# A decoder block's three projection stages: weights loaded and split in quarters of a group, and the second tile turned between the first tile's products

### Which function is being tuned?

```python
def reference(x, norm1_g, w_in, ..., w_out, norm2_g, w_router, ..., normf_g):
    h = x
    for layer in range(DEPTH):                       # DEPTH = 1
        xn = _rmsnorm(h, norm1_g[layer])
        proj = jnp.einsum('bsd,de->bse', xn, w_in[layer])        # 1024 x 2560
        a_u, a_v, q, k, v = jnp.split(proj, cuts, axis=-1)       # 512 columns each
        a_out = _spatial_gating(a_u, a_v, ...)                   # gelu, layer norm, 128x128 mixing
        a_out = _rmsnorm(a_out.reshape(b, s, A_WIDTH), a_out_g[layer])
        q = _apply_rope(q, cos, sin); k = _apply_rope(k, cos, sin)
        b_out = _dilated_mixture(q, k, v)                        # three branches, softmax over them
        b_out = _rmsnorm(b_out, b_out_g[layer])
        mixed = jnp.concatenate([a_out, b_out], axis=-1)
        h = h + jnp.einsum('bse,ed->bsd', mixed, w_out[layer])   # 1024 x 1024
        hn = _rmsnorm(h, norm2_g[layer])
        h = h + _moe(hn, w_router[layer], ...)                   # top 4 of 32 experts
    return _rmsnorm(h, normf_g)
```

### What does the change do?

Each group's weights are loaded, copied and subtracted in four quarters of 128x1024 instead of at once, and a quarter of the third group's load waits only for the same quarter of the raw buffer. ScalarE and VectorE take two quarters of the first group, then the first tile's x, then the rest. TensorE waits for a quarter at a time, and turns tile 1 after tile 0's first product instead of before it. In mixing the order of the loads, of the weight splits and of the first two tiles' coefficients is changed as well. A small activation on the gains loads ScalarE's table ahead of time.

```diff
+CHUNKS = 4
+KC = KD // CHUNKS
...
     def load_weights(self, sp, first=0, last=None):
         for n in range(first, len(self.groups) if last is None else last):
             c0 = self.groups[n]
-            if n >= 2:
-                sp.wait_ge(self.w_lo, n - 1)
-            sp.dma_start(self.raw[n % 2][:], self.w_dram[:, c0:c0 + W].rearrange("(k p) n -> p k n", p=P)
-                         ).then_inc(self.raw_in[n], 16)
+            for c in range(CHUNKS):
+                if n >= 2:
+                    sp.wait_ge(self.w_lo, CHUNKS * (n - 2) + c + 1)
+                sp.dma_start(self.raw[n % 2][:, c * KC:(c + 1) * KC, :],
+                             self.w_dram[c * KC * P:(c + 1) * KC * P, c0:c0 + W].rearrange("(k p) n -> p k n", p=P)
+                             ).then_inc(self.raw_in[n][c], 16)
+    def warm(self, act, func):
+        act.wait_ge(self.g_in, 16)
+        self.nc.scalar.activation(self.warmed[:], self.g[:], func)
+    def weights_hi(self, act, n, chunks=range(CHUNKS)):
+        for c in chunks:
+            act.wait_ge(self.raw_in[n][c], 16)
+            part = slice(c * KC, (c + 1) * KC)
+            self.nc.scalar.copy(self.w[n][:, 0, part, :], self.raw[n % 2][:, part, :]).then_inc(self.w_hi, 1)
+    def weights_lo(self, dve, n, chunks=range(CHUNKS)):
+        for c in chunks:
+            dve.wait_ge(self.w_hi, CHUNKS * n + c + 1)
+            part = slice(c * KC, (c + 1) * KC)
+            self.nc.vector.tensor_tensor(self.w[n][:, 1, part, :], self.raw[n % 2][:, part, :],
+                                         self.w[n][:, 0, part, :].bitcast(F32), ALU.subtract).then_inc(self.w_lo, 1)
     def gemm(self, pe, tile, n, out):
-        if isinstance(tile.t, int) and tile.t == 0:
-            pe.wait_ge(self.w_lo, n + 1)
         for k in range(KD):
+            if first_tile(tile) and k % KC == 0:
+                pe.wait_ge(self.w_lo, CHUNKS * n + k // KC + 1)
...
# gating (ScalarE and VectorE; rotary the same, TensorE with two products)
             def body(tile):
-                if tile.has(1):
+                late = first_tile(tile)
+                if tile.has(1) and not late:
                     f.turn_x(pe, tile.at(1))
                 pe.wait_ge(f.lo_ready, tile.t + 1)
                 for n, read in ((AV, vg_ready), (V, vo_ready), (U, ug_ready)):
+                    if late and n == V:
+                        f.turn_x(pe, tile.at(1))
...
-            act.wait_ge(f.g_in, 16)
+            f.warm(act, ACT.Gelu_apprx_tanh)
             f.scale_x(act, Tile(0, 0))
-            f.weights_hi(act, 0)
+            f.weights_hi(act, 0, range(2))
             f.hi_x(act, Tile(0, 0))
+            f.weights_hi(act, 0, range(2, CHUNKS))
             f.scale_x(act, Tile(0, 1))
...
-            f.weights_lo(dve, 0)
+            f.weights_lo(dve, 0, range(2))
             f.lo_x(dve, Tile(0, 0))
-            f.weights_lo(dve, *range(1, len(f.groups)))
+            f.weights_lo(dve, 0, range(2, CHUNKS))
+            for n in range(1, len(f.groups)):
+                f.weights_lo(dve, n)
...
# mixing, loads
+            f.load_gains(sp)
             load(Tile(0, 0))
+            f.load_weights(sp, last=1)
             load(Tile(0, 1))
-            f.load_gains(sp)
-            f.load_weights(sp)
+            f.load_weights(sp, first=1)
+            sp.dma_start(wr[:], io["w_router"]).then_inc(wr_in, 16)
+            load_x(Tile(0, 0))
+            sp.dma_start(br[:], io["b_router"].to_broadcast([P, E])).then_inc(br_in, 16)
             sp.dma_start(g2[:], io["norm2_g"].to_broadcast([P, D])).then_inc(g2_in, 16)
-            sp.dma_start(wr[:], io["w_router"]).then_inc(wr_in, 16)
-            sp.dma_start(br[:], io["b_router"].to_broadcast([P, E])).then_inc(br_in, 16)
-
-            load_x(Tile(0, 0))
...
# mixing, ScalarE
-            act.wait_ge(f.g_in, 16)
+            f.warm(act, ACT.Exp)
             weights(Tile(0, 0))
+            f.weights_hi(act, 0)
             weights(Tile(0, 1))
-            f.weights_hi(act, 0)
             scale_b(Tile(0, 0))
+            f.weights_hi(act, 1, range(2))
             f.hi_x(act, Tile(0, 0))
-            f.weights_hi(act, 1)
+            f.weights_hi(act, 1, range(2, CHUNKS))
             scale_b(Tile(0, 1))
...
# mixing, VectorE
-            for tile in (Tile(0, 0), Tile(0, 1)):
-                distances(tile)
-                coefficients(tile)
+            distances(Tile(0, 0))
+            coefficients(Tile(0, 0))
+            f.weights_lo(dve, 0)
+            distances(Tile(0, 1))
+            coefficients(Tile(0, 1))
             norm_b(Tile(0, 0))
-            f.weights_lo(dve, 0)
+            f.weights_lo(dve, 1, range(2))
             f.lo_x(dve, Tile(0, 0))
-            f.weights_lo(dve, 1)
+            f.weights_lo(dve, 1, range(2, CHUNKS))
             norm_b(Tile(0, 1))
```

More of the change, by code:

```diff
@@ L129, in at, with first_tile @@
         return Tile(self.i + j // 2, j % 2)
+def first_tile(tile):
+    return isinstance(tile.t, int) and tile.t == 0
 def over_tiles(eng, body, ahead=2, peeled=1):
@@ L161, in __init__ @@
         self.g_in = sem("g_in")
-        self.raw_in = [sem(f"raw_in{g}") for g in range(n)]
+        self.warmed = sb("warmed", [P, KD])
+        self.raw_in = [[sem(f"raw_in{g}_{c}") for c in range(CHUNKS)] for g in range(n)]
         self.w_hi, self.w_lo = sem("w_hi"), sem("w_lo")
@@ L378, in body @@
                     finish(tile.at(-1))
-            act.wait_ge(f.g_in, 16)
+            f.warm(act, ACT.Gelu_apprx_tanh)
             f.scale_x(act, Tile(0, 0))
-            f.weights_hi(act, 0)
+            f.weights_hi(act, 0, range(2))
             f.hi_x(act, Tile(0, 0))
+            f.weights_hi(act, 0, range(2, CHUNKS))
             f.scale_x(act, Tile(0, 1))
-            f.weights_hi(act, *range(1, len(f.groups)))
+            for n in range(1, len(f.groups)):
+                f.weights_hi(act, n)
             over_tiles(act, body, peeled=2)
@@ L516, in body @@
                 for n in range(2):
+                    if late and n:
+                        f.turn_x(pe, tile.at(1))
                     wait(pe, products, 2 * tile.t - 1 + n)
@@ L540, in body @@
                     keep_heads(tile.at(-1))
-            act.wait_ge(f.g_in, 16)
+            f.warm(act, ACT.Copy)
             f.scale_x(act, Tile(0, 0))
-            f.weights_hi(act, 0)
+            f.weights_hi(act, 0, range(2))
             f.hi_x(act, Tile(0, 0))
+            f.weights_hi(act, 0, range(2, CHUNKS))
             f.scale_x(act, Tile(0, 1))
-            f.weights_hi(act, *range(1, len(f.groups)))
+            for n in range(1, len(f.groups)):
+                f.weights_hi(act, n)
             over_tiles(act, body)
@@ L970, in body @@
                 for n in range(2):
+                    if late and n:
+                        turn_mixed(tile.at(1))
                     wait(pe, h_halves, 2 * tile.t + n - 1)
```

### What did one profiled run look like?

The page is one execution under the profiler, slowest core; times in us unless marked ns, Lnnn a source line. Parts: engine busy times, 40 slices in busy tenths (PEclk is TensorE's granted clock), DMA queues, the critical chain, the costliest instruction groups (busy, mean ns, idle before and its releaser), DMA issues. The chain is left out here.

```text
span 4224.3 us, 72896 instructions
## 1 busy us (share of the span) xinstructions
PE 3836.3 (91%) x21852; PEld 3343.9 (79%) x21853; DVE 2709.7 (64%) x5168; ACT 1870.7 (44%) x3501; POOL 1686.8 (40%) x1163
## 2 busy tenths in 40 slices
PE   7996989985994799999999999999999999999975
PEld 6785867774783798988988899888898989898861
DVE  7776546666996465766665566777667555557644
ACT  3222335553330345555463544565555434446533
POOL 0000133674552334534443444454454344445433
PEclk9998999997996899999999999999999999999985
DMA  3112112224440556666573656776667535657654
GB/s 121 50 40 88 45 34 59 62 76 145 156 155 30 169 166 188 210 194 188 170 230 113 187 166 176 222 212 192 192 179 233 153 115 161 171 152 222 188 132 149
DMA packets 474723, 621.93 MB, mean 147 GB/s; under 512 B 70017, under 2 KB 337026, under 8 KB 474338
## 3 DMA queue, kind: packets, MB, share of 16 engines
q1 hardware_dynamic: 420546, 495.09, 36.5%
q0 software_dynamic: 37664, 85.26, 9.9%
q10 hardware_dynamic: 16128, 38.15, 2.3%
HBM read 529.40 MB, written 89.03 MB: 146 GB/s over the span
## 5 line engine op out<-in xcount | busy, mean ns | idle before, releaser
L1636 PE MATMUL ex_ps_ring<-ex_xT,ex_wg 128*128 128x320 f32 (+5 forms) x4096 | 1202.3, 294 | 0.0
L1646 PE MATMUL ex_ps_y<-ex_wd,ex_actT 128*128 128x512 f32 x3888 | 951.7, 401 | 54.9 <-ACT ex_y L1745 36.5
L1634 PE MATMUL ex_ps_ring<-ex_xT,ex_wg 128*128 128x320 f32 (+2 forms) x3840 | 923.5, 326 | 11.0 <-issue 11.0
L1646 PEld LDWEIGHTS ex_ps_y<-ex_wd,ex_actT 128*128 128x128 f32 x3888 | 725.3, 190 | 231.3 <-ACT ex_y L1745 44.5
L1636 PEld LDWEIGHTS ex_ps_ring<-ex_xT,ex_wg 128*128 128x128 f32 x4096 | 774.8, 189 | 12.3
L1796 DVE TENSOR_TENSOR ex_wg<-ex_raw,ex_wg 128x1024 fp32r<-128x1024 f32 x516 | 653.5, 1267 | 163.8 <-ACT ex_wg L1688 96.2
L1634 PEld LDWEIGHTS ex_ps_ring<-ex_xT,ex_wg 128*128 128x128 f32 x3840 | 666.0, 188 | 35.3 <-issue 11.4
L1631 PE MATMUL ex_ps_ring<-ex_xT,ex_wg 128*128 128x384 f32 (+2 forms) x2176 | 683.1, 374 | 3.1 <-DVE ex_wg L1796 1.4
L1560 POOL DMA_INDIRECT hidden<-ex_y,ex_dest x162 | 269.0, 1660 | 887.8 <-ACT ex_y L1745 844.5
L1688 ACT CAST ex_wg<-ex_raw 128x1024 fp32r<-128x1024 f32 x384 | 401.1, 1045 | 351.7 <-PE ex_ps_ring L1636 351.6
L1583 POOL TENSOR_TENSOR ex_up<-ex_gate,ex_up 128x256 f32<-128x256 f32 (+2 forms) x256 | 414.5, 1621 | 283.4 <-DVE ex_up L1839 283.4
(11 more groups left out here) (269 smaller groups left out, 5238.0 us busy)
## 6 DMA issues: line engine op xcount, KB each, us to landing
ex_raw<-in_w_gate_up SPq DMA_DIRECT2D x258, 1024.0 KB, 5.4
ex_raw<-in_w_down SPq DMA_DIRECT2D x128, 1024.0 KB, 5.1
branches<-at_o ACTq DMA_DIRECT2D x48, 264.0 KB, 2.1
mi_rows<-branches SPq DMA_DIRECT2D x16, 792.0 KB, 6.1
at_v<-values SPq DMA_DIRECT2D x48, 256.0 KB, 3.1
ga_x<-in_x SPq DMA_DIRECT2D x16, 512.0 KB, 3.3
ro_x<-in_x SPq DMA_DIRECT2D x16, 512.0 KB, 3.3
mi_x<-in_x SPq DMA_DIRECT2D x16, 512.0 KB, 3.6
```

The lines of the kernel that those rows point to most:

```text
L1634: pe.matmul(ring[i][:, 0:width], hi, xT[:, b, k, 0:width], start=(first and b == 0), stop=False)
L1636: ins = pe.matmul(ring[i][:, 0:width], lo, xT[:, 0, k, 0:width], start=False, stop=last)
L1646: ins = pe.matmul(psY[j][:], actT[:, a, FU * fp + f, j * P:(j + 1) * P], wD[fp][:, b, f, :], start=(fp == 0 and m == 0), stop=(fp == DUNIT ...
```

### How fast was the old version?

| what | value |
|---|---|
| time, median of 3 runs | 4230.96 us (4229.73 to 4233.14) |
| the profiled execution's own time, and its span | 4226.03 us, 4224.3 us |
| mean granted TensorE clock | 0.954 |
| busy share PE, PEld, DVE, ACT, POOL | 91%, 79%, 64%, 44%, 40% |
| first and last start of a gating projection matmul (L224) | 24.6 and 344.4 us |
| the same in rotary | 385.1 and 592.3 us |
| the same in mixing | 1034.5 and 1284.4 us |

### What was predicted before the run?

It took the change to act only where TensorE waits at three stages' starts for VectorE and ScalarE to prepare weights and first tile. Gains of 5, 0.5 and 6.5 us sum to 12 us: likeliest 4219 us, range 4209 to 4227 us.

### What happened to the run time?

About level: a run takes 0.25% more time than it did.

The changed kernel takes 4240.76 us (median of 20 runs, 4233.27 to 4248.07) where the kernel before takes 4229.53 us (median of 20 runs). The ratio is 1.0025, with a 95% interval of 1.0019 to 1.0032: slower by 8 to 14 us.

A forecast was written before the change was run, and what follows sets the result against it.

The forecast's parts named there:

- Gating: Start of gating: no idle wait for ScalarE's copy, 2.2 us of subtraction moved behind tile 0's x; lasting gain 5 us.
- Rotary: Start of rotary: first product at about 378.4 us, tile 1 turned later, its products near 397.5 us; gain 0.5 us.
- Mixing: Start of mixing: first product at 1023 to 1024 us, tile 1's at about 1041.5 instead of 1048.25 us; gain 6.5 us.
- The sum up to the experts stage: Gains at the starts of gating, rotary and mixing together: 12 us.
- The rival that the prediction named: Steady gating and mixing loops absorb the early start, small transfers, splits and semaphores cost 1 us a stage: about 4234 us.

### Why was the prediction wrong?

The prediction forecast 4219 us, 12 us faster, and the kernel came out at 4240.76 us, 0.25% slower (interval 0.19 to 0.32%). Its sum took in the starts of three stages and left the longest stage, the experts, at its old length, because its source was unchanged. That is the step that failed. The change adds 21 instructions to VectorE's program and 20 to ScalarE's in the first stages, so the branches and loops of the experts stage lie that much further on, and both sequencers pause at places where they did not pause before. The experts stage grew from 2617.9 to 2637.4 us, which is 19.5 us against 8.4 us gained ahead of it.

The main cause is shown from both sides. With harmless instructions added to the changed kernel until both engines' code was moved by 128 instructions in all, the experts stage went back to 2616.4 us and the kernel took 4213.92 us, 0.31% below the kernel before (interval 0.19 to 0.43%). With 21 and 20 harmless instructions added to the kernel before, and nothing of the change, it took 4251.29 us, 0.53% more (0.38 to 0.69%). The place of the code costs 1.0025 / 0.9969, some 24 us, by the first pair, and 22 us by the second. The spare tile that the added instructions write is not what costs the time: with 21 columns of it written by VectorE the kernel before took 0.07% more, with 20 columns written by ScalarE 0.37%.

Most of it is ScalarE's: with its code alone moved on to 128 instructions the changed kernel took 4220.46 us, 0.13% below the kernel before (0.02 to 0.25%), and its experts stage 2620.6 us; with 20 copies added on ScalarE alone the kernel before took 0.37% more (0.23 to 0.51%), 16 us. In the changed kernel ScalarE's sequencer pauses 1.3 to 1.6 us (2.1 us once) while it reads the slot table at the turn of each slot, ahead of the first activation on the gate. That activation's idle time at issue rises from 27.0 to 59.8 us. VectorE's pauses are the more striking in the trace, 2.1 us in 13 narrow slots and 4.7 us in four, yet most of each is slack: in the kernel before, brought in by memsets alone, they lengthened the experts stage by 5.1 us and the time by 0.07% (minus 0.02 to plus 0.16%), which is not clear of zero. How much of the loss is VectorE's is not settled: removing its pauses gained nothing measurable while ScalarE's code was out of place (ratio 1.0023 instead of 1.0025) and 6.5 us once it was back, with intervals that overlap.

That the sequencers wait there for instructions is inferred, as no record says what a sequencer waits for in a pause. Four facts of the runs speak for it: the sequencer's record after the pause waits for no semaphore; VectorE's longest pauses follow a branch, and ScalarE's at the turn of a slot stand amid plain register work; all of them go when the code is moved by 128 instructions; and in the changed kernel a packet of the instruction queue starts 1.8 to 2.0 us before each of VectorE's 17 pauses ends and 1.4 to 1.7 us before each of ScalarE's 35 does. This queue moves 2.88 MB in 352 packets, 8.2 kB each; a second one moves 34 packets of 16 kB, none of them after 1500 us. By the Trainium skill (Vector Engine (DVE) Microarchitecture Reference, Instruction fetch and dispatch) an instruction has 64 bytes, so that such a packet would by estimate hold 128 of them. The Trainium skill (Runtime: NRT & Kernel Launch, Instruction fetch mechanics) says that a taken branch whose target lies outside the two pages at hand stalls until a DMA has brought that page. VectorE's pauses of 4.7 to 4.9 us behind a branch, with an instruction packet in each, agree with it. The same section gives refills of 16 KiB; for these two engines the packets of 8.2 kB and the return after 128 instructions count instead.

The other steps, one by one:

- Gating was to gain 5.0 us: half the subtraction of the first weight group behind x, and the wait for ScalarE's whole copy gone. The last projection matmul starts 5.0 us earlier (344.4 to 339.4 us). The step holds.
- Rotary was to gain 0.5 us, since tile 1 is now turned after tile 0's first product, so that tile 2's normalisation follows late. The first product came 12 us earlier (385.1 to 373.1 us), but measured from the stage's first load tile 1's products came only 0.5 us earlier, as forecast. That the 0.5 us came out is in part luck. The prediction's own terms, tile 2's squares at 392.4 us and 5.5 us of work behind them, add up to 397.9 us and not to the 397.5 us it wrote, which is no gain; the squares came 5.35 us after tile 1's turn where it took 6.4 us. Tile 2's products then came 1.1 us late, and over the stage 0.5 us of gating's gain was lost (gain of the last matmul 5.0, then 4.5 us), so that the step was off by 1 us. A term was missing: TensorE now idled 3.50 us before tile 2's turn, where it had been busy before the change, and behind that idle time its granted clock stood at 0.50, which is 1.2 GHz, from 392 to 395 us. Tile 1's 48 products took 12.8 us from start to end instead of 11.2 us.
- Mixing was to gain 6.5 us. The first product came at 1023.01 us, inside the 1023 to 1024 us forecast, but only because the stage had begun 2.35 us earlier; counted from the stage's first load it was 1.4 us late. From the stage's first load, tile 1's products came 5.1 us earlier and the last matmul 4.3 us earlier. One term was too small: the four quarters of the first weight group took VectorE 7.98 us, as GpSimd summed the branches at the same time, where a quarter alone takes 1.2 us. The clock took a part here too: TensorE idled 3.00 us before tile 2's turn, the granted clock stood at 0.50 between 1041 and 1043 us, and 47 of tile 1's products took 12.39 us where 48 had taken 11.16 us.
- The sum up to the experts stage, forecast at 12 us, was 8.4 us in the profiled run and 9.6 us in that with both engines' code moved on. Of what is missing, 2 us went between rotary's last product and mixing's first load, for which no cause was looked for; some came back in the tail of mixing and in routing.
- The rival that the prediction named, small transfers and semaphores that cost 1 us a stage and loops that absorb the start, is not what happened: the starts kept most of their gain. No rival spoke of the place of the code.

### What carries over to other kernels?

In a kernel whose long stage is a loop with branches, count the instructions that a change adds to each engine's program ahead of that loop, and look in the trace at the sequencer's pauses in it before a loss or a gain is put down to the change itself. Here 20 copies of one column on an idle ScalarE cost 16 us of 4230 (10 to 22 us), more than the whole early start gained. Adding idle instructions up to the distance that restores the old place separates the two, and here turned a change that loses 0.25% into one that gains 0.31%.

### What did the runs show of the hardware?

- 20 one-column copies take ScalarE 1.96 us, but by moving its later code they lengthened a stage of 2617.9 us by 22.9 us, in one profiled execution each, and the time by 0.37% (0.23 to 0.51%).
- A view that names a releaser can hide such a pause: VectorE's 4.96 us were put down to a ScalarE copy that had ended 2.7 us before VectorE began.
- A pause of 4.7 us on VectorE in the loop cost its slot 0.9 to 1.4 us only (slot 16 took 69.9 instead of 68.5 us with VectorE's code alone moved); ScalarE's pauses of 3.3 and 1.4 us cost the same slot as much (71.2 us in the changed kernel, 69.8 us with ScalarE's place restored).
- VectorE and GpSimd slow each other: four subtractions of 128x1024 took 7.98 us beside GpSimd's sums, and a GpSimd sum of 128x512 took 2.13 us there and 1.26 us beside VectorE's one-column operations.
- The granted clock of TensorE fell to 0.50 (1.2 GHz) behind an idle time of 3.50 us in rotary and of 3.00 us in mixing, at places where the engine had been busy before the change.
